# Products that nobody reads, in TensorE's pauses around the expert loops

## The edit

A helper issues n products of the identity with the router's weights (128 x 256, float32) into a bank of PSUM whose content is never read afterwards. TensorE runs them at six places: 7 before the transposes of the last tile of the second norm and 3 behind them, 14 between the logits and the wait for the routing (all these in both layers), 40 at the end of layer 0's expert loop, and 5, 5, 2 and 2 behind the transposes of the next norm. They wait for nothing and signal nothing, and no other engine's text is touched.

```diff
+            def keep_busy(n, bank=5):
+
+                for _ in range(n):
+                    mm(PS[:, bank, 0:KT * NE], ident[:, :], rw_sb[:, :, :].rearrange("p k e -> p (k e)"), True, True)
+
             def norm_transposes(n, xbuf, t):
 
...
                     if o > TT:
                         norm_transposes(2 * layer + 1, mxn[layer], t - 1)
+                keep_busy(7, (5, 1)[layer])
                 norm_transposes(2 * layer + 1, mxn[layer], TT - 1)
+                keep_busy(3, (5, 1)[layer])
                 norm_complete(2 * layer + 1)
 
...
                 ins.then_inc(zt_mm, 1)
+                keep_busy(14)
                 pe.wait_ge(s_hot, layer + 1)
 
...
             moe(0, MOE0)
+            keep_busy(40, 1)
             for t in range(TT):
                 norm_transposes(2, xn, t)
+                keep_busy((5, 5, 2, 2)[t], 1)
             norm_complete(2)
             pe.wait_ge(s_small1, 32)
```

## The computation

```python
for layer in range(DEPTH):
    ...
    h = rms_norm(x, norm_mix[layer]) * (1.0 + sc_m) + sh_m
    y = even_mixer(h, ...) if layer % 2 == 0 else odd_mixer(h, ...)
    x = (x + g_m * y).astype(x.dtype)
    h = rms_norm(x, norm_ffn[layer]) * (1.0 + sc_f) + sh_f
    x = (x + g_f * moe_ffn(h, router_w, router_b, moe_w1[layer], moe_w3[layer], moe_w2[layer])).astype(x.dtype)

def moe_ffn(h, router_w, router_b, w1, w3, w2):
    scores = jax.nn.sigmoid(t.astype(F32) @ router_w.astype(F32))
    # best of 4 groups by the sum of its two highest, then the two best experts in it
    ...
    def run_block(args):
        xb, e = args
        hid = jax.nn.silu(xb @ w1[e]) * (xb @ w3[e])
        return hid @ w2[e]
```

## Baseline

| | |
|---|---|
| time, median of 3 (lowest to highest) | 1789.38 us (1784.51 to 1794.53) |
| the profiled execution's own time | 1782.63 us |
| its span | 1781.1 us |
| TensorE (matmul) busy | 1397.4 us, 78% |
| VectorE, ScalarE, GpSimd busy | 536.8, 280.5, 180.2 us |
| mean granted clock of TensorE | 0.899 |
| DMA | 518.10 MB, mean 291 GB/s |

### Its profile

One profiled execution on the slowest core, in us unless ns is written; L12 is line 12 of the kernel. 1 busy time (PEld: TensorE's weight loads), 2 busy tenths in 40 slices (PEclk: granted clock), 3 DMA queues, 4 the chain that ended last, 5 costly groups with the idle time before them and its releaser, 6 DMA issues. The chain is left out here.

```text
span 1781.1 us, 35842 instructions
## 1 busy us (share of the span) xinstructions
PE 1397.4 (78%) x14165; PEld 728.3 (41%) x14166; DVE 536.8 (30%) x1304; ACT 280.5 (16%) x589; POOL 180.2 (10%) x375
## 2 busy tenths in 40 slices
PE   4998987958866889865549999879577698897772
PEld 1433343425533455533214344444244354553441
DVE  1245236143322334322140230132433243332223
ACT  2236535020000000000022620120200000000000
POOL 4001222010100001000020000000000010111002
PEclk8899999979978999978859999989789899999887
DMA  8726680326999998999981134803289999999996
GB/s 251 286 95 249 241 337 1 142 100 275 419 425 420 420 383 327 422 423 424 399 286 47 47 100 169 321 9 133 98 354 421 424 421 423 420 421 423 423 423 233
DMA packets 93044, 518.10 MB, mean 291 GB/s; under 512 B 20408, under 2 KB 20572, under 8 KB 68400
## 3 DMA queue, kind: packets, MB, share of 16 engines
q1 hardware_dynamic: 74256, 491.25, 68.4%
q0 software_dynamic: 18000, 23.80, 4.1%
q10 hardware_dynamic: 720, 2.10, 0.3%
HBM read 498.33 MB, written 18.66 MB: 290 GB/s over the span
## 5 line engine op out<-in xcount | busy, mean ns | idle before, releaser
L1549 PE MATMUL PS<-ring,S 128*32 128x256 f32 (+1 forms) x9088 | 616.1, 414 | 191.2 <-DMA ring<-in_moe_w 138.3
L1549 PEld LDWEIGHTS PS<-ring,S 128*32 128x32 f32 (+1 forms) x9088 | 332.3, 119 | 463.2 <-issue 247.5
L1549 PE MATMUL PS<-ring 128*128 128x512 f32 (+5 forms) x1056 | 445.7, 588 | 15.0 <-issue 4.6
L1549 PEld LDWEIGHTS PS<-ring 128*128 128x128 f32 (+1 forms) x1056 | 192.7, 191 | 257.0 <-issue 238.9
L1549 PE MATMUL PS<-S 128*32 128x256 f32 (+2 forms) x3068 | 193.9, 386 | 42.4 <-DVE S L1362 22.9
L1549 PEld LDWEIGHTS PS<-S 128*32 128x32 f32 (+2 forms) x3068 | 111.8, 113 | 106.7 <-DVE S L1362 26.9
L1381 DVE TENSOR_TENSOR S<-S,PS 128x128 f32<-128x128 f32 x94 | 27.0, 287 | 409.4 <-ACT S L964 282.5
L964 ACT ACTIVATE S<-PS 128x128 f32<-128x128 f32 x64 | 17.7, 277 | 649.0 <-PE PS L1549 649.0
L604 POOL TENSOR_TENSOR cols<-cols 128x1 f32<-128x1 f32 x94 | 17.4, 185 | 871.1 <-DVE S L1390 871.1
L605 POOL DMA_DIRECT2D y_d<-S x94 | 66.3, 706 | 40.0 <-issue 40.0
L1362 DVE TENSOR_TENSOR S<-S 128x128 f32 (+1 forms) x94 | 27.5, 293 | 119.6 <-issue 119.6
(11 more groups left out here) (266 smaller groups left out, 825.2 us busy)
## 6 DMA issues: line engine op xcount, KB each, us to landing
ring<-in_moe_w SPq DMA_DIRECT2D x192, 2048.0 KB, 29.6
ring<-in_ada_w SPq DMA_DIRECT2D x24, 2048.0 KB, 13.3
ring<-in_od_w_in SPq DMA_DIRECT2D x6, 2048.0 KB, 20.8
y_d<-S POOLq DMA_DIRECT2D x94, 128.0 KB, 10.5
ring<-in_ev_w_in SPq DMA_DIRECT2D x5, 2048.0 KB, 14.2
ring<-in_ev_w_out SPq DMA_DIRECT2D x2, 2048.0 KB, 8.9
y_d<-sel SPq DMA_DIRECT2D x8, 512.0 KB, 11.8
ring<-in_od_w_out SPq DMA_DIRECT2D x2, 2048.0 KB, 10.5
```

The source lines that it names most:

```text
L1549: return ten.matmul(out, lhsT, rhs, start=first, stop=last)
```

## Expected

Weights bound the expert loops; before each, a chain of norm, routing and picking has engines waiting for each other. Gains of 4 us between layers, 4.5 before each loop and 1.5 in layer 1 sum to 14 to 15: 1775 us, range 1767 to 1786.

## Timing with the edit

The kernel now needs 1.3% more time.

| | before | after |
|---|---|---|
| time, median (lowest to highest) | 1788.77 us (1784.51 to 1794.53) | 1815.02 us (1802.03 to 1822.32) |
| ratio of the times | | 1.013, 95% interval 1.0083 to 1.0177 |
| profiled execution, its own time | 1782.63 us | 1817.65 us |
| its span | 1781.1 us | 1814.7 us |
| TensorE (matmul) busy | 1397.4 us | 1452.0 us |

The kernel became 26 us slower. (The ratios in this document leave out executions that were disturbed, for both kernels, so they can differ a little from the ratio of the medians.)

A forecast was written before the change was run, and what follows sets the result against it.

The forecast's parts named there:

- Each loop starts that much earlier and takes as long as before: Both expert loops: the 14 to 15 us gained ahead of them reaches the kernel's end, loop times unchanged.
- The strongest way to a slower kernel: Added products run at the low clock and overrun their pauses, some 25 us in all, for 1815 us; slower 0.06.
- the row of picks: Picking before the expert loop, 1.93 us once warm; from it an added product was put at about 0.43 us.
- The gain of the clock: In the chains before each expert loop and between the layers, warmer TensorE saves 14 to 15 us.
- Transposes and logits: Before each expert loop: transposes save 0.8 us, router logits 1.5 us of their 3.23 us.
- Small products of the routing: Before each expert loop: small ones save 0.5 us.
- Picking: Before each expert loop, after the routing: 3.64 us, 1.93 us once warm, saving 1.7 us.
- First hidden products of layer 1: Layer 1: 64 products take 4.92 us where 3.5 would do, adding 1.5 us of gain.
- Between the layers: Saves 4 us: 0.9 us for each of the last two groups of transposes, 2.3 us for the projection.
- The 2.3 us at the projection: Between the layers: the projection's first 16 products take 9.43 us, 7.13 us at full clock, saving 2.3 us.

The follow-up runs named there:

- the eighth: Kernel before plus 28 instructions waiting on a reached semaphore in each of four pauses of layer 1's mixer, no products: 1802.06 us, ratio 1.0011.

## Looking back

### Why the prediction was wrong

**The main cause of the slowdown.** The 408 added instructions moved layer 1's expert loop in TensorE's instruction stream, and there the loop was fetched again and again while it ran, with the DMA engines full of weights. With four instructions that do nothing in the place of each product the kernel takes 1814.56 us, as with the products (1815.02 us; before 1788.77 us). With the products and 104 more such instructions ahead of the loop it takes 1773.35 us. In the traces layer 1's loop takes 451.7 us before, 487.3 us after the change, 490.6 us with idle instructions instead of products, and 453.0 us with the change and the loop moved on. In the changed kernel 13 branches of TensorE over 0.9 us took 76.9 us together; with the loop moved on 4 took 10.3 us. That the fetches wait behind the weights shows in the start of their packets: behind the four long backward branches of the changed kernel (6.6 to 8.7 us, DMA share 0.97 to 1.01) the first packet began 2.4 to 4.6 us after the branch, and behind two forward branches in stretches with a DMA share of 0.03 or less at once, so that these took 2.5 us each (in the kernels with only the products around norm and routing, and with only those between the layers).

On this bears the Trainium skill, Runtime: NRT & Kernel Launch, section Instruction fetch mechanics: instructions arrive in blocks of 16 KiB (256 instructions), TensorE has room for 2048 of them, and a branch taken to a place outside the current window of two blocks waits for a fetch. The packets of 16 KB (1.23 MB in 75) and branches of 5 to 9 us with packets beginning in them agree with the blocks and the wait. The window of two blocks doesn't agree for TensorE here, and the measurement decides: the loop has some 1600 instructions by a count of the program, over six blocks, and with the loop moved on all its backward branches took at most 0.24 us, and the instruction queue began no packet from 1322 to 1726 us. So it was stored whole there, as the room for 2048 allows.

**"Each loop starts that much earlier and takes as long as before."** This is the step that failed. Layer 1's loop started earlier by its stages (2.4 and 3.6 us gained ahead of it) and took 35.6 us longer; layer 0's loop, which the change moved too, took 8.0 us less. The step took unchanged instructions for unchanged time. The trace before had a warning, one backward branch of 7.9 us in layer 0's loop, with 51.7 us of "issue" waits of TensorE in the whole span; the change made these 99.9 us, and with both loops well placed they were 29.4 us.

**The strongest way to a slower kernel**, as the prediction had it, was that the added products run at the low clock and end too late, for 1815 us. The time came out so, the mechanism didn't. 40 products took 17.53 us, inside the forecast of 17 to 20, and 14 took 6.29 us against 6.0. Each product took 0.44 to 0.45 us, as forecast, though the row of picks that the forecast names for it (32 in 1.93 us) doesn't give that figure. A right time is no evidence for the reason given for it.

**The gain of the clock, forecast as 14 to 15 us.** It was measured as 10.0 us: 1783.31 us with idle instructions and both loops well placed, 1773.35 us with products at the same places. These are medians of two sets of runs on different chips, and the figure is loose. By the two ratios to the kernel before (0.9984 and 0.9896) the difference is 0.9%, some 16 us; and with layer 1's loop badly placed the same exchange showed nothing (1814.56 us without products, 1815.02 us with them, each over a range of 17 to 20 us). By terms:
- Transposes and logits, 2.3 us in each layer: right. From the last output block to the router's scores took 14.65 us before and 12.54 us after in layer 0, 14.97 and 12.45 us in layer 1.
- Small products of the routing, 0.5 us in each layer: nothing to speak of. The transposition of the logits took 1.08 us before and after, and the counting products, in layer 0, 0.56 us before and 0.52 us after.
- Picking, 1.7 us in each layer: nothing. The 14 products run while the routing is computed, but behind the routing come 3.5 us (layer 0) and 3.25 us (layer 1) in which nothing fills TensorE, and the picks ran at the low clock again: 3.64 us in both layers, against 3.41 and 3.64 us before. The forecast had not asked what stands between the last product and the picks.
- First hidden products of layer 1, 1.5 us: not shown to be the products' doing. They went from 4.92 to 3.89 us, but in three kernels with idle instructions alone they took 3.66, 3.87 and 6.52 us. In layer 0, of which the forecast says nothing, they went from 3.66 to 5.63 us (granted clock 1.00 from 400 to 405 us before, 0.60 from 410 to 415 us after), which took back most of what the transposes and logits had gained there; with the loop moved on they took 3.66 us again. The same 64 products take 3.66 to 6.59 us in eight traces, with and without the change, as the clock rises sooner or later behind the picks. The lines are those of layer 1 before, after, and with idle instructions in the place of each product:

```profile
1291.66 4.92 PE L1549 MATMUL PS<-ring,S 128*32 128x256 f32 x64 [1.77 <-DVE S L1377]
...
1289.31 3.89 PE L1549 MATMUL PS<-ring,S 128*32 128x256 f32 x64 [1.77 <-DVE S L1377]
...
1294.07 3.87 PE L1549 MATMUL PS<-ring,S 128*32 128x256 f32 x64 [1.77 <-DVE S L1377]
```

- Between the layers, 4 us: 2.4 us. The 40 products ended 5.64 us before the first transposes, which took 1.97 us as before, and the five products behind these took 4.41 us (granted clock 0.50 from 910 to 915 us) and held the next transposes back. The 2.3 us at the projection came (9.43 to 7.04 us; 8.40 to 9.97 us in four traces without products there).

**What the forecast time was worth.** With the loop moved on the change gives 1773.35 us, close to the 1775 us forecast, but not by that sum: the better place of layer 0's loop, which no one had planned, took part (467.9 us before, 458.7 us there; 458.5 us with idle instructions and no product). The two parts alone gave 1772.29 us (around norm and routing) and 1788.6 us (between the layers), and their difference too is partly place, since only the first moves layer 0's loop. The first part alone is as fast as the whole change with the loop moved on, both loops being well placed in both, and the second alone is as fast as the kernel before (ratio 1.0016, interval 0.9974 to 1.0058): the products between the layers shortened their own stage and gave no time of the kernel that these runs can show.

**What stays open.** Which places are bad. A count of the blocks of 256 instructions that the loop touches, seven or eight, fitted seven traces and missed in the eighth: at a place with eight, layer 1's loop had no long backward branch in the one profiled execution. What would fit all of them is that the number of instructions in the eighth block matters (some 25 there with none, 42 in layer 0's loop before with one or two, 64 in the changed kernel with four); that rests on a count of the program and few traces and wasn't tried.

### What to carry to other kernels

A kernel with long loops at run time has a variable that no line of it names: where the loop stands in the instruction stream. Before a small change of the instruction count is judged, compare the row of the instruction queue, the "issue" waits and the longest branches of both traces, and run the change once with the same number of idle instructions in its place and once with some added; here moving one loop changed the time by 41.7 us, where the change itself was worth some 10. And where products are to keep the clock up, look at the last pause before the work they are meant for: here it was 3.25 to 3.5 us long, and the picks behind it ran at the low clock.

### What the runs showed that was not expected

- A branch of TensorE took 0.2 us as a rule, and a long one in the DMA-bound loops mostly 4 to 8.7 us, with packets of instructions arriving behind it. A long backward branch meant the whole loop again: in the eight traces there are 12, and behind each of them 9 to 12 packets began within 70 us. It could bring a long forward branch with it, as in the pause of 13.7 us for two in a row.
- A bad place isn't equally bad each time. Layer 0's loop at one and the same place had one long backward branch (two traces) or two (a third), and took 465.6 to 475.7 us. The kernel before ranged from 1775.56 to 1801.28 us over the 26 later runs that the ratios count. With both loops well placed the change ranged over 5.7 us in four runs, and the kernel with idle instructions over 13.9 us in ten, so that place is not all of that spread.
- The clock in layer 0's attention takes one of two courses with the same instructions. Two runs whose programs are equal up to there (only norm and routing; the change with the loop moved on) show, in that order:

```profile
280.00:300.00 20.00, 14.66 (x78) 8.28 (x78) 11.64 (x42) 11.24 (x34) 5.69 (x16) 1.00 0.00 0
300.00:320.00 20.00, 15.98 (x61) 7.64 (x60) 7.44 (x22) 6.38 (x17) 0.00 (x0) 1.00 0.40 158
```

```profile
280.00:300.00 20.00, 15.44 (x61) 7.67 (x61) 9.75 (x34) 8.99 (x26) 5.11 (x14) 0.76 0.00 0
300.00:320.00 20.00, 15.19 (x61) 7.63 (x58) 8.22 (x27) 8.64 (x24) 0.58 (x2) 0.76 0.02 5
```

The granted clock is 1.00 in one and 0.76 in the other, and the output projection is reached 10.0 us later (318.9 and 328.9 us). In the eight traces the last block of the output projection came at 365.5 to 371.0 us in the four with 1.00, and at 376.0 to 380.8 us in the four with 0.76 to 0.83. The profiled execution of the changed kernel had the course at 0.76 and that of the kernel before the one at 1.00, so 9.8 of the 33.6 us between their spans isn't the change's.
